# Wide products placed otherwise between the small steps of a linear-attention round

### What is the reference?

```python
proj = jnp.einsum('btd,dc->btc', u, w_in)              # u = rmsnorm(x)
# group A, per head: stabilised mLSTM, chunkwise
s = jnp.einsum('bthd,bjhd->btjh', q, k) * W
num = jnp.einsum('btjh,bjhe->bthe', s, v) + inter[..., None] * jnp.einsum('bthd,bhde->bthe', q, C)
# group B, per head: gated DeltaNet, WY form
kk = jnp.einsum('bthd,bjhd->btjh', k, k)               # the Gram product
A = jnp.where(strict, beta[:, :, None, :] * kk * decay, 0.0)
rhs = beta[..., None] * (v - eG[..., None] * jnp.einsum('bthd,bhde->bthe', k, S))
Wv = lax.linalg.triangular_solve(Amat, rhs, left_side=True, lower=True, unit_diagonal=True)
o = eG[..., None] * jnp.einsum('bthd,bhde->bthe', q, S) + jnp.einsum('btjh,bjhe->bthe', qk, Wv)
S_new = jnp.exp(GL)[..., None, None] * S + jnp.einsum('bjh,bjhd,bjhe->bhde', jnp.exp(GL[:, None] - G), k, Wv)
# both groups, gated
out = jnp.einsum('btc,cd->btd', mix, w_out)
x = x + rmsnorm(out, norm_post_mix)
g, up = split(jnp.einsum('btd,df->btf', rmsnorm(x, norm_pre_ffn), w_gate_up))
x = x + rmsnorm(jnp.einsum('btf,fd->btd', silu(g) * up, w_down), norm_post_ffn)
```

### What was edited?

Only the three lists differ. In `ROUND` the gap behind `ss` takes three parts for two, and the cuts between `p2` and `p4` fall between own-token units, not in them (before, `p3` stood between parts 10 and 11 and `p4` between 13 and 14 with `q4` behind part 14; after, 9 to 11, 12 and 13, 14 and 15 stand together). The gaps before `p5` and before `w0` have one part less. `st` and `m_st` stand together, with two parts ahead of them. `DENSE_ROUND` has the same cuts, with 8 and 9, 10 and 11, 12 and 13, 14 and 15 as its gaps, and more parts later; its last all-token parts, 36 to 39, now come behind `q6`. `LAST_ROUND` has two parts behind `ss` and then one to a gap; one part is left behind `m_tro`, where four were.

```diff
-ROUND = ["ss", 2, "kk", "trk", 2, "p1", 1, "q1", 2, "p2", 1, "q2", 3, "p3", 1, "q3", "trv", "m_trk", "m_sc", 2,
-         "p4", 1, "q4", 3, "p5", 1, "q5", "m_trv", 2, "p6", 1, "q6", "m_num", 2,
-         "w0", 1, "s1", 1, "x1", 2, "w1", 1, "s2", 1, "x2", 2, "w2", 1, "o", 1, "st", 1, "m_st", 2, "ms", "m_tro", 99]
-
-DENSE_ROUND = ["ss", 3, "kk", "trk", 3, "p1", 2, "q1", 3, "p2", 2, "q2", 4, "p3", 2, "q3", "trv", "m_trk", "m_sc", 3,
-               "p4", 2, "q4", 5, "p5", 2, "q5", "m_trv", 4, "p6", 2, "q6", "m_num", 3,
-               "w0", 1, "s1", 1, "x1", 2, "w1", 1, "s2", 1, "x2", 2, "w2", 1, "o", 1, "st", 1, "m_st", 2, "ms", "m_tro"]
-LAST_ROUND = [x // 2 if isinstance(x, int) else x for x in ROUND]
+ROUND = ["ss", 3, "kk", "trk", 2, "p1", 1, "q1", 2, "p2", 1, "q2", 3, "p3", 2, "q3", "trv", "m_trk", "m_sc", 2,
+         "p4", 1, "q4", 2, "p5", 1, "q5", "m_trv", 2, "p6", 1, "q6", "m_num", 1,
+         "w0", 1, "s1", 1, "x1", 2, "w1", 1, "s2", 1, "x2", 2, "w2", 1, "o", 2, "st", "m_st", 2, "ms", "m_tro", 99]
+
+DENSE_ROUND = ["ss", 3, "kk", "trk", 3, "p1", 2, "q1", 2, "p2", 2, "q2", 2, "p3", 2, "q3", "trv", "m_trk", "m_sc", 4,
+               "p4", 2, "q4", 5, "p5", 2, "q5", "m_trv", 5, "p6", 2, "q6", "m_num", 4,
+               "w0", 1, "s1", 1, "x1", 2, "w1", 1, "s2", 1, "x2", 2, "w2", 1, "o", 2, "st", "m_st", 2, "ms", "m_tro"]
+LAST_ROUND = ["ss", 2, "kk", "trk", 1, "p1", "q1", 1, "p2", "q2", 1, "p3", "q3", "trv", "m_trk", "m_sc", 1,
+              "p4", "q4", 1, "p5", "q5", "m_trv", 1, "p6", "q6", "m_num",
+              "w0", 1, "s1", 1, "x1", 1, "w1", 1, "s2", "x2", 1, "w2", 1, "o", "st", "m_st", "ms", "m_tro", 99]
 ROUNDS = [ROUND] * (H - 2) + [DENSE_ROUND, LAST_ROUND]
```

### What did one profiled run look like?

One profiled execution on the slowest core, in us unless ns is written; L12 is line 12 of the kernel. 1 busy time (PEld: TensorE's weight loads), 2 busy tenths in 40 slices (PEclk: granted clock), 3 DMA queues, 4 the chain that ended last, 5 costly groups with the idle time before them and its releaser, 6 DMA issues.

```text
span 850.0 us, 11392 instructions; the slowest of 8 cores (843.9 to 850.0 us)
## 1 busy us (share of the span) xinstructions
PE 720.0 (85%) x4472; PEld 435.3 (51%) x4472; DVE 283.6 (33%) x723; ACT 222.9 (26%) x570; POOL 40.2 (5%) x113
## 2 busy tenths in 40 slices
PE   5998999999999999999988899975666676575676
PEld 4786987879788787969444433311111111111112
DVE  6873574645557464655141300000000000000002
ACT  6543443635344363443221110000000000000001
POOL 1030010101001010100000000000000000000000
PEclk9998999999999999999999799999999999999998
DMA  9999855563645546365699999999999999999994
GB/s 274 347 301 344 248 172 204 152 259 109 204 160 171 201 153 258 106 228 191 214 327 341 328 333 344 346 347 330 339 347 345 327 337 350 343 337 337 344 348 166
DMA packets 34522, 231.85 MB, mean 273 GB/s; under 512 B 4653, under 2 KB 5045, under 8 KB 7333
## 3 DMA queue, kind: packets, MB, share of 16 engines
q1 hardware_dynamic: 33013, 227.43, 77.7%
q0 software_dynamic: 1312, 3.65, 2.9%
q10 hardware_dynamic: 144, 0.04, 0.0%
HBM read 228.62 MB, written 2.49 MB: 272 GB/s over the span
## 4 chain that ended last, share of the span: by engine, by line
PE 49%; DMA 41%; ACT 5%; DVE 3%; issue 2%; SPq 0%; ACTq 0%; DVEq 0%
PE psum L841 30%; DMA raw<-in_w_gate_up 24%; DMA raw<-in_w_down 8%; PE psum L845 7%; PE psum L847 6%; PE psum L846 6%; DMA raw<-in_w_in 4%; DMA raw_states<-in_w_down 4%; ACT sg L619 2%; ACT whi L441 1%; DMA x_t<-in_x_t 1%; DVE dec L1187 0%; DVE kn L1187 0%; PE psum L965 0%; PE psum L1069 0%
## 5 line engine op out<-in xcount | busy, mean ns | idle before, releaser
L841 PE MATMUL psum<-raw,u 128*36 128x512 f32 x656 | 155.1, 606 | 63.1 <-DMA raw<-in_w_gate_up 59.0
L845 PE MATMUL psum<-u_hl,whi 128*128 128x276 f32 x512 | 162.1, 317 | 1.4 <-DVE wlo L447 1.4
L847 PE MATMUL psum<-u_hl,wlo 128*128 128x276 f32 x512 | 149.1, 291 | 0.0
L846 PE MATMUL psum<-u_hl,whi 128*128 128x276 f32 x512 | 148.9, 291 | 0.0
L841 PEld LDWEIGHTS psum<-raw,u 128*36 128x36 f32 x656 | 35.3, 114 | 179.7 <-DMA raw<-in_w_gate_up 107.9
L845 PEld LDWEIGHTS psum<-u_hl,whi 128*128 128x128 f32 x512 | 97.8, 191 | 11.0 <-issue 8.4
L846 PEld LDWEIGHTS psum<-u_hl,whi 128*128 128x128 f32 x512 | 97.8, 191 | 0.0
L847 PEld LDWEIGHTS psum<-u_hl,wlo 128*128 128x128 f32 x512 | 97.4, 190 | 0.0
L841 PE MATMUL psum<-raw,fh 128*36 128x512 f32 x304 | 73.2, 608 | 24.2 <-DMA raw<-in_w_down 24.2
L1187 DVE TENSOR_SCALAR gu_rows<-psum,r_ffn 36x512 f32<-36x512 f32 x11 | 8.3, 756 | 241.5 <-PE psum L841 241.5
L447 DVE TENSOR_TENSOR wlo<-raw,whi 128x1024 fp32r<-128x1024 f32 x64 | 80.2, 1259 | 7.6 <-ACT whi L441 7.5
(11 more groups left out here) (252 smaller groups left out, 752.3 us busy)
## 6 DMA issues: line engine op xcount, KB each, us to landing
raw<-in_w_gate_up SPq DMA_DIRECT2D x82, 1024.0 KB, 32.9
raw<-in_w_in SPq DMA_DIRECT2D x64, 1024.0 KB, 7.2
raw<-in_w_down SPq DMA_DIRECT2D x37, 1024.0 KB, 32.8
raw<-in_w_out SPq DMA_DIRECT2D x16, 1024.0 KB, 6.6
raw_states<-in_w_down SPq DMA_DIRECT2D x6, 1024.0 KB, 32.7
raw_states<-in_w_gate_up SPq DMA_DIRECT2D x6, 1024.0 KB, 33.6
x_t<-in_x_t SPq DMA_DIRECT2D x4, 552.0 KB, 8.5
bcast<-gate_rows POOLq DMA_DIRECT2D x7, 202.5 KB, 6.3
```

The costliest lines, as they stand in the source:

```text
L841: return pe.matmul(out, a, b, start=start, stop=stop, skip_group_check=True)
L845: pe.matmul(out, w_high, u_hl[:, k, 0, :], start=start, stop=False)
L846: pe.matmul(out, w_high, u_hl[:, k, 1, :], start=False, stop=False)
L847: return pe.matmul(out, w_low, u_hl[:, k, 0, :], start=False, stop=stop)
```

### How fast was the old version?

| | |
|---|---|
| time, median of 3 runs | 851.51 us (850.98 to 851.73) |
| the profiled execution's own span, slowest core | 850.0 us |
| spans of the 8 cores | 843.9 to 850.0 us |
| granted TensorE clock, mean of a core | 0.985 to 0.992 |
| TensorE busy | 720.0 us, 85% |
| chain that ended last | PE 49%, DMA 41%, ACT 5%, DVE 3%, issue 2% |
| one of the rounds 1 to 5 | 49.7 to 49.9 us, TensorE busy 48.9 to 49.1 us in it |
| DMA in those rounds | 179 to 180 GB/s, share 0.52 to 0.54 |
| six small products `p` or `q`, right behind an own-token part | 0.75 us |
| the same, right behind an all-token part | 0.65 us |

### What did the forecast say?

TensorE was taken to bound the kernel until about 409 us, the weight loads from there on. Gains of 3.4 + 1.0 + 3.3 = 7.7 us, less 1.2, left 6.5 us: 845.0 us, range 842.0 to 849.5.

### Faster or slower?

The edit saved 1.0% of the run time.

The kernel took 842.7 us, the median of four executions (841.75, 842.08, 843.32 and 890.38 us), beside 851.34 us before, also the median of four. In some executions the cores of a die show a lower granted clock and the time is longer, as in the one of 890.38 us (0.81 to 0.84 on four cores, 0.99 on the others): they count in the medians given and are left out of every ratio. The ratio is 0.9896, 95% interval 0.9880 to 0.9911: about 8.8 us, or 1.0%, less.

The account below looks back on a forecast made before the run.

Parts of the forecast that it names:

- the 1.2 us taken off for thinner gaps: Gaps ahead of w0 and p5: one part less each, VectorE may keep p6 waiting; a loss of 0.2 us a round.
- the wait ahead of the Gram product: Rounds' Gram product waits for kn, 3.4 us over five rounds; one all-token part more ahead covers it.
- a loss of 9 us against 7.7 gained: Slower case: VectorE's filling work over 1.5 us late for p6 and w0 in six rounds, about 853.5 us; chance of slower 0.05.
- What brings the last part of w_in forward brings the end forward by as much.: End of projection: the buffers wait for that part, so the kernel's end moves forward by the same time.
- What only quickens the last round brings nothing.: Last round: with its gaps filled it ends sooner, but the loads are saturated there, so it gains nothing.
- The uncut units and fewer switches: Seven rounds: joins of own-token parts at 0.13 us, one small product fewer, one switch saved; 0.5 us a round, 3.3 in all.
- The dense round, 1.0 us for wlo and its share of 0.5: Dense round: q6 and the mLSTM product now precede part 36, removing 1.0 us of wlo wait, plus the per-round 0.5 us.

### Why was the prediction right?

The forecast was 845.0 us, 6.5 us less than before; measured were 842.7 us and 8.8 us less by the ratio. The direction, the places and the two stages were right. One step failed, the 1.2 us taken off for thinner gaps, where the runs show nothing lost. One term was too small, the wait ahead of the Gram product, and two came out right in sum but not item by item. Two figures also don't follow from their own terms: 0.5 us over seven rounds is 3.5 and not 3.3, and a loss of 9 us against 7.7 gained makes 852.8 us and not 853.5.

**The main cause.** The kernel is bound by TensorE until the last part of w_in and by the weight loads from there to the end, and the change takes 8.7 us from the first stage. In each of rounds 1 to 5 it takes 1.24 us (49.80 to 48.56): 0.75 by one more part of wide products ahead of the Gram product, which covers the wait for the normalised keys, and 0.50 by leaving whole the units for the core's own tokens (runs of fp32 matmuls of 512 columns, which small products had cut in two). With each of the two alone the kernel took 847.93 and 847.84 us for 851.73, ratios 0.9952 and 0.9957. The dense round, the last that works on w_in, gives 1.39 us, and with its list alone the kernel took 850.31 us, ratio 0.9978. With 1.26 us for round 0 (below) these make 8.85 us, beside 8.8 measured.

**"What brings the last part of w_in forward brings the end forward by as much."** Right. The first part of w_out, which follows it, came at 395.91 us for 404.61 (medians of the cores), and from there to the end it was 441.32 us for 441.13, the same as far as can be told: over all six kernels the medians of this stretch lie between 440.7 and 442.3 us. The buffers where the operands of the projection were become free with that last part; the DMA share, 0.18 in the 7 us before it, was 0.91 in the next 18 us and 0.99 from there (0.32, 0.90 and 1.00 after the change). The Trainium skill, "DMA: Bandwidth & Descriptors", section "Where 436 GB/s comes from", puts what HBM gives one core at about 358 GB/s, the 716 GB/s of a stack divided by its two cores. The trace comes near it, with 340 to 343 GB/s at a share of 1.00.

**"What only quickens the last round brings nothing."** Right. With that list alone the last round was about 2 us shorter and the kernel took 852.54 us for 851.73, ratio 1.0012 (1.0000 to 1.0024). Between 427 and 480 us, most of that round, the DMA share is 0.99 with and without it.

**The wait ahead of the Gram product, put at 3.4 us over five rounds.** Too small, for two reasons. The window in which the waits were read began at 63 us, and the same wait stood in round 0, at 61 to 62 us, with 0.74 to 0.77 us on each of the eight cores; so there were six. And 0.1 us more goes with it, as the Gram product takes 0.57 us to the next group when it follows an all-token part, and 0.68 when it follows an own-token part. From start to start the wait costs 0.75 us, a little more than the 0.68 of idle time that the trace records, and the part costs 0.87 us in its new place for 0.77 in the old. The net was 0.75 us a round. Six times that is 4.5 us; with this edit alone 4.1 us were measured (2.8 to 5.3).

**The uncut units and fewer switches, an estimate of 0.5 us a round.** Right in size, and partly by luck: 0.50 us, with the units whole and nothing else changed. The estimate had two or three joins, 0.1 us for one small product and one switch more saved. The trace has two joins, 0.26 us, and 0.37 us from small steps, chiefly two groups of six matmuls that now have an all-token part behind them or on both sides, less 0.09 us as the all-token parts are cut into more runs. The switch was nothing: with `st` and `m_st`, the two state updates, together, the stretch from `o`, the last step of the chunk chain, to the end of the round took 7.61 us for 7.63.

The 0.13 us for each join reads off the starts: one part, four recorded matmuls, takes 0.99 us, two together take 1.85, so four more cost 0.86, which is 0.215 us apiece, and the first four carry 0.13 us above that. The Trainium skill, "TensorE: Matmul & The Clock Gate", section "Back-to-back issue gap", gives N / 2.4 + 2.5 ns for an isolated gap, 216 ns for 512 columns, and says that in a stream of weight loads and matmuls it counts too much, with 131 ns measured. Here, in fp32 and at a granted clock of 1.00, the trace agrees with the formula and not with the 131 ns.

**The thinner gaps, for which 1.2 us were taken off.** This step failed: there was nothing to take off. The fear was that VectorE, with a split and a convolution between its copy of `p5` and its work on `q5`, would keep `p6` waiting, the more so as the transposes of own tokens no longer stand between `p5` and `q5`. In no round from 1 to 5, on no core, does `p6` or the first step of the chunk chain, `w0`, wait after the change, and with the units whole, which thins the same gaps, the round gained all that the joins and small steps gave. What the step left out is that the transposes, now ahead of `p5`, also bring forward ScalarE's copies and its first tap, on which VectorE's convolution waits. The convolution before, round 3, core 5 (start us, us, group, idle time ahead):

```profile
240.25 1.60 DVE L1187 SCALAR_TENSOR_TENSOR y<-stage,convw,y 128x279 f32<-128x279 f32 x3 [0.59 <-ACT y L619]
```

VectorE in round 3 of the kernel after, core 2:

```profile
233.82 0.29 DVE L1189 COPY pb<-psum 128x128 f32<-128x128 f32 x1 [1.96 <-PE psum L843]
234.03 1.22 DVE L449 TENSOR_TENSOR wlo<-raw,whi 128x1024 fp32r<-128x1024 f32 x1
235.16 1.59 DVE L1189 SCALAR_TENSOR_TENSOR y<-stage,convw,y 128x279 f32<-128x279 f32 x3
236.67 0.30 DVE L1189 COPY_PREDICATED tinv<-joins,psum 128x128 f32<-128x128 uint8 x1
236.87 0.29 DVE L1189 COPY_PREDICATED uinv<-joins,psum 128x128 f32<-128x128 uint8 x1
...
239.82 0.30 DVE L1189 COPY_PREDICATED uinv<-joins,psum 128x128 f32<-128x128 uint8 x1
```

and the steps of TensorE that need two of these results, `p6` the `tinv` of 236.67 and `w0` the `uinv` of 239.82:

```profile
237.13 0.55 PE L843 MATMUL psum<-tinv,nat 128*128 128x64 f32 x4
...
240.38 0.38 PE L843 MATMUL psum<-vb_tok,uinv 128*128 128x128 f32 x2
```

The convolution starts at 235.16 right behind the split, with ScalarE's tap done 1.5 us earlier; before, VectorE stood idle for 0.59 us at that point, until the tap came. So the result for `p6` is there at 236.97, 0.16 us before `p6` starts, and the one for `w0` at 240.12, 0.26 us early; before, they were 0.37 and 1.03 us early. With the idle time of before still in its place `p6` would have waited some 0.4 us, by an estimate from these rows. No kernel was run with the thin gaps and the transposes where they were, so that the transposes paid for the gaps is read from the traces and not shown by a run. Little slack is left in either place.

**The dense round, 1.0 us for wlo and its share of 0.5.** Right in sum: 1.39 us up to the first part of w_out. But the wait for the low half of the weights is nearly all of it, 1.3 us from start to start, where the trace records 1.04 of idle time. No join was gained: the own-token parts of this round take 7.38 us for 7.39.

**Round 0, where the sum put a wait at nothing.** The list of waits that the prediction read has 2.5 us for `tinv`, the inverse, between the two rows that it used, and the sum has no term for it. They are two waits of round 0. One is 0.2 us on every core and gone after the change; the other was 0.39 to 2.31 us on six cores at 68 to 70 us before, and 0.26 to 1.25 us on four after. Round 0 took 1.74 us less (medians of the cores), and without the second wait 1.26 us less, 49.20 for 50.46, as the other rounds do. In the two kernels that changed only the last or only the dense round it took 50.7 and 50.9 us for 51.1, so the round differs by that much with the same list; whether the change shortens the wait stays open. On one core it was followed by more. TensorE of core 5, the slowest of the kernel before, as the wait ends:

```profile
70.20 1.28 PE L841 MATMUL psum<-tinv,nat 128*128 128x64 f32 x6 [2.31 <-DVE tinv L1187]
```

and the window behind it (us, busy us and instructions of each engine, clock, DMA share and GB/s):

```profile
70.20:76.70 6.50, 6.50 (x30) 6.37 (x30) 2.76 (x5) 1.27 (x5) 0.00 (x0) 0.50 1.00 350
```

The granted clock was 0.50 for 6.8 us, the lower of its two levels (1.2 GHz). That core's round 0 took 55.84 us; 3.1 us of it, beside the wait, are more than on the other cores.

### What carries over to other kernels?

Find the stage boundary after which a saturated engine sets the end, and count only what moves that boundary: here 8.7 us ahead of it came through whole and about 2 us behind it gave nothing. A wait that returns in each round can be covered with a part of independent work that is at least as long (0.87 us for a wait of 0.75 here), and a list of waits has to begin where the first round does and be read whole. When work is moved, follow its results too: with the transposes earlier ScalarE was fed sooner, and by the traces that made up for the thinner gaps behind them.

### What did the runs show of the hardware?

How long the same small group holds TensorE depends on its neighbours: from start to start, six small matmuls of a `p` or `q` product took 0.49 us between all-token parts, 0.57 to 0.60 with an own-token part on one side, and 0.67 or 0.68 with one on both (only `p1` took 0.60 between all-token parts). A cut in a run of fp32 matmuls of 512 columns costs 0.13 us. The trace shows no idle time for either, as the modelled ends overlap; only the distance from start to start shows them, and with the units whole they made 0.50 us in each of six rounds, 3.0 us in all.

TensorE's clock fell for a while right behind a single wait, on two of the 48 cores traced. After a wait of 2.31 us on one core of the kernel before, the granted clock was 0.50 for 6.8 us, and after one of 1.8 us, on one core of the kernel with only a part more ahead of the Gram product, for 3.4 us. On none of the other 46 did it fall in the rounds up to 400 us, not even behind a wait of 1.92 us.
